# The sample rows' transposes of a key or value unit, moved into the next unit

### What does this kernel compute?

```python
h = rms_norm(x, norm_mix)                  # prompt 1024 x 1024, sample 64 x 1024
qa, ka, va, qb, kb, vb, ga, gb = split(h @ w_in)   # widths 768 x3, 512 x3, 1024 x2
o_a = windowed attention(qa, ka, va)       # 12 heads, three windows, caches for the sample
o_b = stick-breaking attention(qb, kb, vb) # 8 heads, paged cache for the sample
x += (sigmoid(ga) * (o_a @ w_branch_a) + sigmoid(gb) * (o_b @ w_branch_b)) @ w_out
x += cross_attention(rms_norm(x), memory); x += squared_relu_mlp(rms_norm(x))
y = rms_norm(x)                            # ka, va, kb, vb are outputs too, row by row
```

### What was edited?

`turn_rows` gets the list of the groups that it transposes. After a unit, only the first two groups of the unit before are transposed; the third, the sample rows' single transpose, is issued inside the unit that follows, after the nine matmuls of its first contraction tile. `unit_split` takes the key of the unit whose third group it is to issue there. After the last unit the third group of the last unit but one follows at once, then all three groups of the last unit. VectorE's, ScalarE's and GpSimd's programs are as they were.

```diff
--- before.py
+++ after.py
@@ -1007,7 +1007,7 @@
                         last = pe.matmul(out, w, rhs[:, k, a:b], start=(k == 0), stop=(k == len(lhs) - 1))
                 last.then_inc(s_lin, 1)
 
-            def unit_split(key, high, low, rhs_high, rhs_low):
+            def unit_split(key, high, low, rhs_high, rhs_low, after_first=None):
 
                 u = unit_no[key]
                 free_set(u)
@@ -1020,6 +1020,8 @@
                         last = pe.matmul(out, wl, rhs_high[:, k, a:b], start=False, stop=(k == len(high) - 1))
                     if key == first[-1] and k < len(high) - 1:
                         last.then_inc(s_hk, 1)
+                    if k == 0 and after_first is not None:
+                        turn_rows(after_first, (2,))
                 last.then_inc(s_lin, 1)
 
             def first_products(c, k0):
@@ -1054,11 +1056,11 @@
                     last = pe.transpose(psum[:, at + k * P:at + k * P + n], src[0:n, k * P:(k + 1) * P], ident[0:n, 0:n])
                 last.then_inc(s_ht, 1)
 
-            def turn_rows(key):
+            def turn_rows(key, groups):
 
                 unit_emptied(pe, key)
                 src = kaT[:, key[1], :] if key[0] == "ka" else stg[:, staged_no[key] % 2, :]
-                for j in range(3):
+                for j in groups:
                     i = turn_base[key] + j
                     if i >= 2:
                         pe.wait_ge(s_nv, i - 1)
@@ -1081,6 +1083,7 @@
                 last.then_inc(s_nt, 1)
 
             def project():
+                begun = None
                 for n, key in enumerate(first):
                     pe.wait_ge(s_wl, n + 1)
                     high = column_tile(w0H[:, n % 2, :], KT, P, 0)
@@ -1089,7 +1092,8 @@
                         first_products(2, 0)
                         first_products(2, 4)
                     else:
-                        unit_split(key, high, low, h0H, h0L)
+                        unit_split(key, high, low, h0H, h0L, begun)
+                        begun = None
                     if n in (2, 3):
                         if n == 3:
                             pe.wait_ge(s_he, row_at[("mem", 0)] + 1)
@@ -1104,8 +1108,10 @@
                         turn_memory_rows("ck")
                         turn_memory_rows("cv")
                     if n and first[n - 1] in turn_base:
-                        turn_rows(first[n - 1])
-                turn_rows(first[-1])
+                        begun = first[n - 1]
+                        turn_rows(begun, (0, 1))
+                turn_rows(begun, (2,))
+                turn_rows(first[-1], (0, 1, 2))
 
 
             def turn_chunk(i):
```

### What did one profiled run look like?

One profiled execution on the slowest core, in us unless ns is written; L12 is line 12 of the kernel. 1 busy time (PEld: TensorE's weight loads), 2 busy tenths in 40 slices (PEclk: granted clock), 3 DMA queues, 4 the chain that ended last, 5 costly groups with the idle time before them and its releaser, 6 DMA issues.

```text
span 2196.9 us, 32384 instructions
## 1 busy us (share of the span) xinstructions
PE 2081.6 (95%) x13864; PEld 1773.3 (81%) x13864; DVE 913.3 (42%) x1148; ACT 597.7 (27%) x952; POOL 101.7 (5%) x180
## 2 busy tenths in 40 slices
PE   7999999999987579999999999899999999999998
PEld 6999999999975465666666775698999888899996
DVE  6112011112212846777744224644433444443436
ACT  5311111111133135666611234521111211111113
POOL 3120011000120000000000000000000000000000
PEclk9999999999999889999999999999999999999999
DMA  6777764211277337777643221111111111111102
GB/s 211 251 260 250 260 227 161 75 39 54 54 260 251 122 134 241 252 246 246 225 165 140 85 72 44 32 55 39 57 40 39 39 39 47 49 40 57 39 20 82
DMA packets 146129, 274.59 MB, mean 125 GB/s; under 512 B 10922, under 2 KB 83395, under 8 KB 145219
## 3 DMA queue, kind: packets, MB, share of 16 engines
q1 hardware_dynamic: 129874, 181.50, 25.4%
q10 hardware_dynamic: 2656, 46.80, 6.3%
q0 software_dynamic: 13456, 44.23, 6.0%
HBM read 244.72 MB, written 73.77 MB: 145 GB/s over the span
## 4 chain that ended last, share of the span: by engine, by line
PE 88%; DVE 4%; ACT 3%; DMA 2%; issue 2%; SPq 0%; ACTq 0%; DVEq 0%
PE psum L1720 18%; PE psum L1016 14%; PE psum L1020 14%; PE psum L1018 14%; PE psum L1007 5%; PE psum L1558 3%; PE psum L1510 2%; PE psum L1369 1%; PE psum L1542 1%; PE psum L1586 1%; PE psum L1370 1%; PE psum L1371 1%; PE psum L1614 1%; PE psum L1412 1%; PE psum L1302 1%
## 5 line engine op out<-in xcount | busy, mean ns | idle before, releaser
L1016 PE MATMUL psum<-h0H,w0H 128*128 128x368 f32 (+1 forms) x1080 | 239.1, 330 | 1.8 <-DVE w0L L2339 1.8
L1020 PE MATMUL psum<-h0H,w0L 128*128 128x368 f32 (+1 forms) x1080 | 237.1, 328 | 0.0
L1018 PE MATMUL psum<-h0L,w0H 128*128 128x368 f32 (+1 forms) x1080 | 237.1, 328 | 0.0
L2662 DVE TENSOR_TENSOR xt<-psum,xt 128x1024 f32<-128x1024 f32 x144 | 176.1, 1223 | 138.8 <-PE psum L1720 138.8
L1016 PEld LDWEIGHTS psum<-h0H,w0H 128*128 128x128 f32 x1080 | 184.5, 188 | 2.2 <-DVE w0L L2339 2.1
L1020 PEld LDWEIGHTS psum<-h0H,w0L 128*128 128x128 f32 x1080 | 185.6, 188 | 0.0
L1018 PEld LDWEIGHTS psum<-h0L,w0H 128*128 128x128 f32 x1080 | 185.6, 188 | 0.0
L1720 PE MATMUL psum<-wH,hidH 128*128 128x512 f32 (+1 forms) x576 | 177.8, 390 | 0.0
L1720 PE MATMUL psum<-wH,hidL 128*128 128x512 f32 (+1 forms) x576 | 177.7, 390 | 0.0
L1720 PE MATMUL psum<-wL,hidH 128*128 128x512 f32 (+1 forms) x576 | 177.3, 389 | 0.0
L2339 DVE TENSOR_TENSOR w0L<-RA,w0H 128x1024 fp32r<-128x1024 f32 x46 | 56.3, 1225 | 279.1 <-ACT w0H L1771 279.0
(11 more groups left out here) (309 smaller groups left out, 2853.9 us busy)
## 6 DMA issues: line engine op xcount, KB each, us to landing
RA<-in_cache_sb_k SPq DMA_DIRECT2D x128, 256.0 KB, 3.8
RA<-in_cache_sb_v SPq DMA_DIRECT2D x128, 256.0 KB, 4.1
RA<-in_w_in SPq DMA_DIRECT2D x46, 512.0 KB, 6.2
PA<-in_w_up SPq DMA_DIRECT2D x16, 1024.0 KB, 5.4
PA<-in_w_down SPq DMA_DIRECT2D x16, 1024.0 KB, 4.9
out<-in_cache_win_k ACTq DMA_DIRECT2D x8, 2040.0 KB, 9.3
out<-in_cache_win_v ACTq DMA_DIRECT2D x8, 2040.0 KB, 15.2
RA<-in_cache_win_k SPq DMA_DIRECT2D x26, 512.0 KB, 6.4
```

Source lines behind the costliest of these rows:

```text
L1016: pe.matmul(out, wh, rhs_high[:, k, a:b], start=(k == 0), stop=False)
L1018: pe.matmul(out, wh, rhs_low[:, k, a:b], start=False, stop=False)
L1020: last = pe.matmul(out, wl, rhs_high[:, k, a:b], start=False, stop=(k == len(high) - 1))
L2662: nc.vector.tensor_tensor(xt[0:n, t, :], psum[0:n, at:at + 1024], xt[0:n, t, :], ALU.add).then_inc(s_ev, 1)
```

### How fast was the old version?

| | |
|---|---|
| time, median of 3 runs | 2195.36 us (2194.7 to 2196.8) |
| profiled execution: time, span | 2198.72 us, 2196.9 us |
| TensorE matmul busy | 2081.6 us, 95% |
| VectorE, ScalarE, GpSimd busy | 913.3, 597.7, 101.7 us |
| chain that ended last: TensorE, VectorE, ScalarE | 88%, 4%, 3% |
| L1016, L1018, L1020 in the opening, 1080 matmuls each | 239.1, 237.1, 237.1 us |
| mean granted TensorE clock | 0.986 |

### Faster or slower?

Faster: a run takes 0.55% less time than it did.

The kernel after takes 2184.6 us (median of five runs, 2183.87 to 2186.49); the kernel before took 2195.36 us in the five runs beside it (2194.51 to 2200.19). The ratio is 0.9945, 95% interval 0.9934 to 0.9956: 10.8 us faster, where 6.4 were forecast with a range that ended at 2185.0.

What follows compares the result with a forecast made beforehand. TensorE was taken to set the pace between 300 and 445 us. Waits saved in 18 turns, 7.4 to 9.2 us, less 1.8 us for second changes, gave net 6.5 us: 2189.0 us, range 2185.0 to 2194.0.

Steps and rivals of the forecast that it cites:

- The way and the cause: In a turn, the last transpose waits for VectorE's copy of the first group; nine matmuls, about 1.5 us, would hide it.
- a second step between transposes and matmuls: In each of 18 split turns, a second change between transposes and matmuls was estimated to cost 0.1 us, 1.8 in all.
- the size of the wait: Before a turn's last transpose, TensorE loses 0.41 to 0.51 us; over 18 turns 7.4 to 9.2 us saved.
- TensorE set the pace there: Between 300 and 445 us TensorE is busy 141.81 of 145 us, VectorE 25.31, so TensorE's idle time lies on the path.
- later stages kept the gain: After the turns, later stages should keep the net 6.5 us, as their loads are released by the same matmuls.
- VectorE's later third copy: On VectorE, the copy of a turn's third group comes 1 us later, within its slack.
- the weights' low half: On VectorE, the weight halves behind the third copy come 1 us later, within its slack.
- The way to the slower side: A transpose amid accumulating matmuls drains the array, some 0.8 us against 0.5 saved: 2200.5 us; slower by over 0.2%: 0.05.

### Why was the prediction wrong?

The way and the cause were right, the size was not: 6.4 us forecast, 10.8 measured, and the range of 2185 to 2194 us missed by 0.4. The forecast was a sum over the 18 turns of a unit's rows that the change splits: a wait of 0.41 to 0.51 us a turn is saved, 7.4 to 9.2 us, and 0.1 us a turn, 1.8 us, is paid for a second step between transposes and matmuls; net 6.5.

**The cause.** In the kernel before, TensorE stood still in every one of 20 turns, because the transpose of the 64 sample rows goes into the PSUM bank of the first four transposes and waits until VectorE has copied that bank out. The change puts nine matmuls into that wait. It came to 0.58 us in six turns and 0.65 in twelve (13.48 and 13.55 us from turn to turn before, 12.90 after), 11.3 us together, beside the 10.8 measured. Two runs show that it is the wait. With the transpose left in its old place, but put into the end of the second four's bank, over a part of a token tile, so that it waits for no copy, the kernel took 2185.86 us against 2196.11 before and had 12.90 or 12.91 us from turn to turn. With the wait lengthened by one copy it took 2207.44 us, 0.60 more a turn in the trace. The clock is no rival: the granted clock was 1.00 from 310 to 600 us in all five traces.

**The step that failed: the size of the wait.** The prediction took 0.41 to 0.51 us a turn. The lower figure was the idle time that the trace marks ahead of the transposes, the upper one the late start of the waiting transpose in a single turn. Three things were wrong with them.

- Marked idle begins at the modelled end of the transpose ahead, not where the next could have started. Eight transposes are shown with 1.03 us and the last of them with 0.27, so the eighth starts 0.76 us after a turn's start and ends at 1.03. Where nothing was waited for, the ninth started at 0.87; in twelve turns of the kernel before it started at 1.45. So 0.58 was lost and 0.42 marked.
- The single turn that was read was one of the six short ones, 0.51 late; twelve were 0.58 late. The mean of the 18 is 0.56, against the 0.46 in the middle of the prediction's range. With the first point this makes 1.7 us over 18 turns.
- After the waiting transpose the matmuls came back 0.10 us later, after one that had not waited 0.02 to 0.03. These 0.07 us a turn, 1.3 in all, are part of what the wait cost and were not counted. The weight loads show what had gone: the waiting transpose's load begins together with it, where without a wait it begins 0.16 us ahead.

The right size stood in the trace of the kernel before, in rows that the prediction did not use. Ahead of the waiting transposes' weight loads it marks 0.65 us of idle in the twelve turns and 0.58 or 0.59 in the six, which is the whole price; with the wait lengthened by a copy it marks 1.25, which is 14.15 - 12.90.

**The cost that came to nothing.** 1.8 us were taken off for a second step between transposes and matmuls in each of 18 turns. With one step (the wait removed, nothing moved) and with two (the change) the distance from turn to turn is alike within 0.01 us. The matmuls behind a transpose do lose their 0.07 to 0.09 us a second time, but the lone transpose adds only 0.02 us between the starts of its neighbours, where a ninth in a row adds 0.11. 1.7 + 1.3 + 1.8 = 4.8 us, which is 11.3 less the 6.5 of the forecast.

**What held.** TensorE set the pace there, and later stages kept the gain: the MLP took 711.8 us from its first to its last start in both traces. VectorE's later third copy cost nothing; the weights' low half, which was to come 1 us later, came 0.49 later, ten microseconds ahead of its use. The way to the slower side, an array drained by a transpose amid accumulating matmuls at some 0.8 us, did not come: the matmuls follow the transpose by 0.02 us, and the first three then take 0.59 where others take 0.50. (Its price was also added up wrong: 0.3 us in 18 turns gives 2200.8 us and not 2200.5.)

The Trainium skill, "Perfetto Trace Analysis", section "Summary: the profiler window per engine type", says that a TensorE instruction is shown from the start of its prefetch to an end that is only estimated. The traces here agree in what follows from it: starts, and the distance of turns, gave the 0.65 us, and idle time marked from modelled ends gave 0.42. The same page of the Trainium skill, section "Identifying the Most-Contended Engine", warns that matmul busy time is a poor measure of how close a kernel is to its roofline, because the instructions are pipelined; here it fell by 2.9 us while the time fell by 10.8.

### What carries over to other kernels?

What a wait costs a pipelined engine is read from starts: the distance from one repeat of the pattern to the next, with the wait and without it, over all the repeats and not one of them. Before there is a kernel without the wait, look at both kinds of rows of TensorE. Idle marked ahead of the matmul was too little each time (0.42 us for 0.65, nothing for 0.18). Idle marked ahead of its weight load was right where the wait stood among transposes (0.65 for 0.65, 1.25 for 1.25) and too much where matmuls stood ahead of it (0.28 for 0.18). Where a small piece of work waits for another engine's copy of a buffer, put independent work of at least the copy's whole delay ahead of it: nine matmuls of 1.5 us hid it here, while three of 0.57 us left 0.10 to 0.18 us a turn, a quarter of the gain.

### What did the runs show of the hardware?

A float32 transpose of 64 sample rows between two float32r matmuls of an accumulation that stays open cost no more than one at the end of a row of transposes: 12.90 us from turn to turn with the one, 12.90 or 12.91 with the other. From the start of a turn's first transpose to TensorE's start after the copy of the first four it took 1.38 or 1.45 us: VectorE's copy began 0.63 or 0.70 us after that start, it took 0.69, and TensorE started 0.06 after its end. So the two kinds of turns differ ahead of the copy; why, no run tells. Single executions of kernels whose instructions are the same up to there began their first turn between 312.0 and 314.5 us, so a difference of 2 us between two traces is not yet the change's.
